# Straight expert code, and sums of squares for the q, k and xq norms as two fp32r products

### What does this kernel compute?

```python
def rmsnorm(x, g):
    xf = x.astype(jnp.float32)
    y = xf * lax.rsqrt(jnp.mean(xf * xf, axis=-1, keepdims=True) + EPS)
    return (y * g.astype(jnp.float32)).astype(x.dtype)
...
q = rmsnorm(q.reshape(B, S, N_ATT_HEADS, ATT_HEAD_DIM), q_g)       # dilated attention, k likewise
...
q = rmsnorm(xq.reshape(B, S, XATT_HEADS, XATT_HEAD_DIM), xq_g)     # memory attention
...
xe = jnp.take(t, idx, axis=0)                                      # 16 experts
hid = jax.nn.silu(jnp.einsum("ecd,edf->ecf", xe, w_gate)) * jnp.einsum("ecd,edf->ecf", xe, w_up)
ye = jnp.einsum("ecf,efd->ecd", hid, w_down) * gate[..., None].astype(h.dtype)
```

### Which lines change?

The expert loop is written out as straight code, and PE's wait ahead of the bodies for the columns of the top-k lists (which DVE makes) is taken out with its semaphore. For the q, k and xq segments ACT squares the segment twice, once into an fp32r tile and once into an fp32 one; DVE subtracts the first from the second into a low part, as the first thing of the next tick; PE sums the two with fp32r ones in two products, after MID + 2 = 4 slices of the next segment in place of 2. The memory's keys keep the one fp32 product.

```diff
...
     L_ = small("row_sum", 6)
     lnL = small("ln_sum", 6)
     rL = small("inv_sum", 6)
+    ones_r = small("ones_r", P, F32R)
+    pair_ones_r = small("pair_ones_r", P, F32R)
     nmax = small("neg_max", 6)
     lse = small("lse", 6)
     assert o <= 6400, o
...
     V = [at(f"V{i}", [P, 14, P], F32, W + 51200 + 7168 * i) for i in range(2)]
     vT = at("vT", [P, NT], F32, W + 65536)
     sq = [at(f"sq{i}", [P, 512], F32, W + 70656 + 2048 * i) for i in range(2)]
+    sqh = [at(f"sq_hi{i}", [P, 512], F32R, W + 21504 + 2048 * i) for i in range(2)]
+    sql = [at(f"sq_lo{i}", [P, 512], F32R, W + 25600 + 2048 * i) for i in range(2)]
     Pm = [at(f"Pm{i}", [P, 2, 256], F32, W + 74752 + 2048 * i) for i in range(3)]
     PT = [at(f"PT{i}", [P, 4, P], F32, W + 80896 + 2048 * i) for i in range(2)]
 
...
                     step(nc.vector.scalar_tensor_tensor(out[:], dwork[:, 0, 0:P], 1.0 / (mask + 1),
                                                         dwork[:, 2, 0:P], ALU.mult, ALU.add))
 
+            nc.vector.tensor_copy(ones_r[:], ones[:])
+            nc.vector.tensor_copy(pair_ones_r[:], pair_ones[:])
+
             for n in range(NM):
                 rows_normed(dve, n)
                 if n == 0:
...
     seg_done = sem("seg_done")
     seg_free = sem("seg_free")
     sq_ready = sem("sq_ready")
+    sq_parts = sem("sq_low_parts")
     ss_done = sem("ss_done")
     lnexp = sem("lnexp")
     sc_done = sem("scores_done")
...
     EXTRA = 14
     COMBINED = {3: (0,), 4: (1, 2)}
     MID = 2
+    MEM_NORMS = XH
     LATE = 6
     ticks = [dict(seg=s if s < NSEG else None, units=[], rounds=[], combine=[], amid=[], after=[])
              for s in range(NSEG + EXTRA)]
...
                     act.wait_ge(seg_done, s + 1)
                     if norm_no[s] >= 2:
                         act.wait_ge(seg_free, norm_segs[norm_no[s] - 2] + 1)
+                    if not sg["mem"]:
+                        nc.scalar.activation(sqh[norm_no[s] % 2][:, 0:sg["nt"]], bank[s % 3][:, 0:sg["nt"]], ACT.Square)
                     nc.scalar.activation(sq[norm_no[s] % 2][:, 0:sg["nt"]], bank[s % 3][:, 0:sg["nt"]],
                                          ACT.Square).then_inc(sq_ready, 1)
                 for what, v in tk["after"]:
...
                     ins = nc.vector.tensor_copy(V[m % 2][0:ln, i:i + b - a, :], src[0:ln, a:b, :])
                     a = b
                 ins.then_inc(s_vcp, 1)
+
+            def square_lo(s):
+                m, nt = norm_no[s], segs[s]["nt"]
+                dve.wait_ge(sq_ready, m + 1)
+                nc.vector.tensor_tensor(sql[m % 2][:, 0:nt], sq[m % 2][:, 0:nt], sqh[m % 2][:, 0:nt].bitcast(F32),
+                                        ALU.subtract).then_inc(sq_parts, 1)
 
             def finish(s):
 
...
             rows_normed(dve, NM)
             for t, tk in enumerate(ticks):
                 s = tk["seg"]
+                if t >= 1 and t - 1 in norm_no and not segs[t - 1]["mem"]:
+                    square_lo(t - 1)
                 units_steps(tk["amid"])
                 if t >= 1 and t - 1 < NSEG:
                     finish(t - 1)
...
                     pe.wait_ge(lnexp, 2 * m - 1)
                 if bc_before(s):
                     pe.wait_ge(c_bu, bc_before(s))
-                w = ones if sg["place"][0] in ("memk", "xq") else pair_ones
-                nc.tensor.matmul(misc[:, 0:sg["nt"]], w[:], sq[m % 2][:, 0:sg["nt"]], start=True,
+                if sg["mem"]:
+                    nc.tensor.matmul(misc[:, 0:sg["nt"]], ones[:], sq[m % 2][:, 0:sg["nt"]], start=True,
+                                     stop=True).then_inc(ss_done, 1)
+                    return
+                pe.wait_ge(sq_parts, m + 1 - MEM_NORMS)
+                w = ones_r if sg["place"][0] == "xq" else pair_ones_r
+                nc.tensor.matmul(misc[:, 0:sg["nt"]], w[:], sqh[m % 2][:, 0:sg["nt"]], start=True, stop=False)
+                nc.tensor.matmul(misc[:, 0:sg["nt"]], w[:], sql[m % 2][:, 0:sg["nt"]], start=False,
                                  stop=True).then_inc(ss_done, 1)
 
             def bc_before(s):
...
                     {"lse": lse_rows, "scores": scores, "transposes": transposes, "values": pv}[what](v)
 
             for t, tk in enumerate(ticks):
+                mid = MID + 2 * (t >= 1 and t - 1 in norm_no and not segs[t - 1]["mem"])
                 if tk["seg"] is not None:
-                    product(tk["seg"], range(MID))
+                    product(tk["seg"], range(mid))
                 if t >= 1 and t - 1 in norm_no:
                     square_sums(t - 1)
                 rows = ROW_TICKS.get(t, ())
...
                 two = len(tk["rounds"]) > 1 and tk["seg"] is not None
                 apart = two or len(rows) > 1 or t == 0
                 if apart:
-                    product(tk["seg"], range(MID, LATE))
+                    product(tk["seg"], range(mid, LATE))
                 if two:
                     v_round(rounds_done[0])
                     rounds_done[0] += 1
                 for n in rows[t > 0:]:
                     rows_transposed(pe, n, pair_bank, n)
                 if tk["seg"] is not None:
-                    product(tk["seg"], range(LATE if apart else MID, KD))
+                    product(tk["seg"], range(LATE if apart else mid, KD))
                 for _ in tk["rounds"][two:]:
                     v_round(rounds_done[0])
                     rounds_done[0] += 1
...
     first_index = sem("first_gather_index")
     tk_tr = sem("topk_transposed")
     packed = sem("prompt_rows_packed")
-    cols_ready = sem("topk_columns")
     lists_ready = sem("lists_reversed")
     prompt_tr = sem("prompt_lists_transposed")
     merging = sem("merge_step")
...
 
         for i in range(PACK):
             body(i, i, 0, i > 0, True)
-        with eng.Fori(1, GROUPS - 1) as g:
+        for g in range(1, GROUPS - 1):
             for i in range(PACK):
                 body(PACK * g + i, i, g, True, True)
         for i in range(PACK):
...
                 nc.vector.tensor_copy(idx_c[1][rows, :], bank[5][rows, k:NEXP:PACK])
             dve.wait_ge(prompt_tr, 2)
             nc.vector.tensor_copy(gates_c[1][:], bank[4][:, P:P + NEXP])
-            nc.vector.tensor_copy(idx_wc[:], bank[4][:, P + NEXP:P + 2 * NEXP]).then_inc(cols_ready, 1)
+            nc.vector.tensor_copy(idx_wc[:], bank[4][:, P + NEXP:P + 2 * NEXP])
 
             dve.wait_ge(e_lo_d, 1)
             lo(0, 0, 1)
...
                                           ident[0:NEXP, 0:NEXP])
             ins.then_inc(prompt_tr, 1)
             x_rows(0, pair_bank)
-            pe.wait_ge(cols_ready, 1)
             run_experts(pe, body)
 
     ctx.close()
```

### What does the profiler show before the change?

How to read it: one execution, slowest core, us unless ns; L and a number is a source line. 1 busy time by engine, 2 the same in 40 slices (tenths; PEclk the granted TensorE clock), 3 DMA queues, 4 the chain that set the end, 5 groups by cost and what they waited for, 6 DMA issues and landing times. The chain is left out here.

```text
span 2334.8 us, 34182 instructions
## 1 busy us (share of the span) xinstructions
PE 2239.1 (96%) x13633; PEld 1773.9 (76%) x13633; DVE 1085.4 (46%) x1494; ACT 907.2 (39%) x1416; POOL 486.8 (21%) x296
## 2 busy tenths in 40 slices
PE   7999999999999999999999999969999999999998
PEld 5877766666788888888887878857777776777775
DVE  5444445544532332000116453585666565665663
ACT  6434343434510001211112123335656565656563
POOL 0011110110300000000000001423554454455443
PEclk9999998999999999999999999979999999999999
DMA  6300000001011111222326566547887887788875
GB/s 198 109 28 28 19 28 19 19 19 55 1 46 36 36 37 58 82 81 82 97 71 200 166 198 207 173 161 267 318 303 275 303 321 257 294 296 315 300 282 167
DMA packets 192904, 347.38 MB, mean 149 GB/s; under 512 B 12929, under 2 KB 124289, under 8 KB 192257
## 3 DMA queue, kind: packets, MB, share of 16 engines
q1 hardware_dynamic: 181792, 314.02, 38.6%
q0 software_dynamic: 10368, 31.46, 4.7%
q10 hardware_dynamic: 608, 0.00, 0.0%
HBM read 302.46 MB, written 42.99 MB: 148 GB/s over the span
## 5 line engine op out<-in xcount | busy, mean ns | idle before, releaser
L2404 DVE TENSOR_TENSOR elo<-eraw,ehi 128x2048 fp32r<-128x2048 f32 x143 | 376.4, 2658 | 226.6 <-ACT ehi L2327 226.5
L2327 ACT ACTIVATE ehi<-eraw 128x2048 fp32r<-128x2048 f32 x189 | 358.7, 1923 | 186.6 <-DMA eraw<-in_w_eu 132.4
L2302 POOL TENSOR_TENSOR elo<-eraw,ehi 128x2048 fp32r<-128x2048 f32 x47 | 226.3, 4814 | 378.0 <-ACT ehi L2327 378.0
L2565 PE MATMUL bank_pair<-ehi,tokens_hi_lo 128*128 128x512 f32 x1024 | 285.3, 396 | 6.6 <-issue 6.6
L2565 PEld LDWEIGHTS bank_pair<-ehi,tokens_hi_lo 128*128 128x128 f32 x1024 | 191.6, 190 | 58.2 <-issue 19.8
L1400 PE MATMUL bank_pair<-hT_hi,whi 128*128 128x512 f32 (+1 forms) x576 | 204.0, 354 | 1.2 <-PEq L1190 1.2
L1401 PE MATMUL bank_pair<-hT_lo,whi 128*128 128x512 f32 (+1 forms) x576 | 204.0, 354 | 0.0
L1402 PE MATMUL bank_pair<-hT_hi,wlo 128*128 128x512 f32 (+1 forms) x576 | 203.7, 354 | 0.0
L981 PE MATMUL bank_pair<-hT_hi,whi 128*128 128x512 f32 (+1 forms) x528 | 202.0, 383 | 0.0
L982 PE MATMUL bank_pair<-hT_lo,whi 128*128 128x512 f32 (+1 forms) x528 | 189.2, 358 | 0.0
L983 PE MATMUL bank_pair<-hT_hi,wlo 128*128 128x512 f32 (+1 forms) x528 | 188.9, 358 | 0.0
(11 more groups left out here) (302 smaller groups left out, 4104.9 us busy)
## 6 DMA issues: line engine op xcount, KB each, us to landing
eraw<-in_w_eg SPq DMA_DIRECT2D x64, 1024.0 KB, 7.9
eraw<-in_w_eu SPq DMA_DIRECT2D x64, 1024.0 KB, 8.5
eraw<-in_w_ed SPq DMA_DIRECT2D x64, 1024.0 KB, 8.4
raw<-in_w_in SPq DMA_DIRECT2D x64, 512.0 KB, 4.2
scratch_g<-sig SPq DMA_DIRECT2D x24, 640.0 KB, 3.4
sig<-scratch_g SPq DMA_DIRECT2D x24, 512.0 KB, 3.6
wbr<-in_w_bc SPq DMA_DIRECT2D x16, 384.0 KB, 4.4
xt<-in_x SPq DMA_DIRECT2D x10, 512.0 KB, 4.3
```

The lines of the kernel that those rows point to most:

```text
L2302: nc.gpsimd.tensor_tensor(elo[jn % NES][:], eraw[raw_slot(i, jn)][:], ehi[jn % NES][:].bitcast(F32), ALU.subtract).then_inc(e_lo_p, 1)
L2327: nc.scalar.activation(ehi[j % NES][:], eraw[raw_slot(i, j)][:], ACT.Copy).then_inc(e_hi, 1)
L2404: nc.vector.tensor_tensor(elo[j % NES][:], eraw[raw_slot(i, j)][:], ehi[j % NES][:].bitcast(F32), ALU.subtract).then_inc(e_lo_d, 1)
L2565: ins = nc.tensor.matmul(sums[:, a, :], t, w[:, kk, 512 * a:512 * a + 512], start=(k == 0 and n == 0), stop=(k == KD - 1 and n == 2))
```

### What were the times without the change?

| | |
|---|---|
| time, median of 3 runs | 2335.91 us (2334.21 to 2337.07) |
| the profiled execution: its time / its span | 2336.5 us / 2334.8 us |
| PE busy | 2239.1 us (96% of the span) |
| DVE / ACT / POOL busy | 1085.4 / 907.2 / 486.8 us (46 / 39 / 21%) |
| stretch 200 to 400 us: PE / DVE / ACT busy, granted clock | 188.50 / 97.06 / 80.14 of 200.00 us, 0.96 |
| stretch 400 to 600 us: PE / DVE / ACT busy, granted clock | 185.33 / 94.67 / 80.52 of 200.00 us, 0.96 |
| stretch 1500 to 2330 us: PE / DVE / ACT / POOL busy, granted clock | 796.43 / 513.98 / 458.26 / 379.18 of 830.00 us, 0.98 |

### What did the forecast say?

PE was taken to bound both places. 16 us from the products, less 4.5 of waits, plus 7 from the loop gave 18 to 19 us less: 2317 us, 8 in 10 between 2308 and 2328.

### Did it help?

Change in run time: +0.42%.

The kernel became slower: 2346.81 us median of 5 runs (2339.58 to 2348.48) against 2334.72 us (2334.21 to 2337.07), a ratio of 1.0042 (taken over the executions; the two medians alone give 1.0052), 95% interval 1.003 to 1.0053. The forecast was 2317 us. The profiled execution is the fastest of the five, 2339.58 us with a span of 2337.9 us, so its trace shows 3.1 us of the 12 that the medians differ by; the rest is taken up with the second experiment.

A forecast was written before the change was run, and what follows sets the result against it.

The forecast's parts named there:

- What the products save: Sums of squares: two fp32r products replace one fp32 product, 0.40 us less in 32 segments, 0.20 in 16: 16 us.
- What the loop costs: Expert loop: straight code removes PE's idle time at the jump and the slower products behind it, 6.3 us, plus perhaps 1.
- The 1 us added for the loop's exit: End of the expert loop: straight code perhaps saves 1 us more there.
- What pays for it: Before the sums: the longer chain makes 16 ticks of 256 columns wait some 0.3 us longer each, 4 to 5 us.
- the other ticks: Ticks not of 256 columns: four slices of the next segment, 2.8 us at 512 columns, should hide the 2.1 us chain.
- The part that was sized: The 16 ticks of 256 columns: chain of 2.1 us against 1.4 us of cover, some 0.3 us wait each.
- the way to the other side: DVE's queue: subtraction behind earlier unit work, all 48 sums wait 0.7 us, 34 us back, about 2346 us; slower: 0.04.

The follow-up runs named there:

- the second experiment: The changed kernel with the expert loop put back, leaving the two-product sums (the wait for the top-k columns stays out): 2356.51 us, ratio 1.0071 against the kernel before.

### Why was the prediction wrong?

**Main cause.** PE waits 24.5 us, in 20 of the 48 segments, for a subtraction on DVE that the old sums did not need. With that subtraction and its wait taken out, and PE's products kept, the kernel took 2315.93 us in place of 2346.81. With the subtraction only moved ahead of DVE's combining work it took 2337.16.

**What the products save (forecast 16 us): held.** Two fp32r products of 512 columns hold PE for 0.46 us where one fp32 product held it for 0.86. With the subtraction and its wait taken out the kernel is 11.6 us faster than with straight code alone; the 4.4 us that this lacks of 16 were not traced to a cause.

**What the loop costs (forecast 7 us): held.** With straight code alone the kernel took 2327.5 us against 2335.82, 8.3 us less. In the trace the 4.96 us of idle time at the jump and the slow 48 products behind it (12.47 us, now 11.10) are gone, 6.3 us together. The 1 us added for the loop's exit shows in no row: the trace before has no gap there.

**What pays for it (forecast 4 to 5 us of waits): the step that failed.** The forecast added up the durations on the way from a segment's end to the sums, two squares and a subtraction, set them against the products of the next segment that cover them, and said that the other ticks should hide it since "ACT and DVE are under half busy there". What it put at nothing in its sum is the time that the subtraction spends in DVE's queue behind the work of the tick before: it began up to 10.5 us after the squares, behind 1.22 us of weight split or the whole combining of the head groups. Those waits are 12 and come to 19.9 us, the longest 5.63 us (the old sums waited 1.46 us there). Moving the subtraction ahead of the combining took 10 us off the waits. DVE's busy share, 106 us of the 200 from 400 to 600 us, says nothing of where in its queue an instruction stands.

The part that was sized came out by luck. A chain of 2.1 us over 1.4 us of cover leaves 0.7 us in each of the 16 ticks of 256 columns, 11 us, and not the 0.3 us that the forecast wrote. Measured are 0.57 us in 8 of them where DVE stood ready, 4.5 us: near the total forecast, but from half as many waits of twice the size.

The forecast named this queue as the way to the other side, and with it 2346 us, which is what was measured. That too is chance: it had 0.7 us at all 48 sums, 34 us, where the trace has 24.5 us in 20, most of it in a few long waits at places that the program shows, and the rest of the loss goes with the granted clock.

The Trainium skill, in "TensorE: Matmul & The Clock Gate", section "Architectural detail: the array is 16× 32×32, not 1× 128×128", says that ACT and DVE are strict FIFO, while PE can pull a weight load ahead. By that rule the subtraction cannot pass the combining, and the trace agrees: at the last segment the squares were ready at 601.50 us and the subtraction began at 609.24, when the combining was through.

**The sum.** For the profiled execution: 6.7 us gained in the expert stage, 16 by the products, 24.5 lost in waits, which makes 1.8 us slower; measured are 3.1 us (a span of 2337.9 against 2334.8). The medians differ by 9 us more, and the forecast had no term for that. It goes with the granted clock: 0.985 over the span of the traced execution, which is the fastest, and 0.977 to 0.979 in the other four, 6.7 to 8.9 us longer; the kernel before had 0.981 to 0.986 in 15 executions. In the run that kept the loop and had only the new sums, the same 24.5 us of waits stood beside a granted clock of 0.95 over the attention in place of 0.97, and its end came 7.3 us later. So the rest is put down to clock time; as no slower execution of the changed kernel was traced, that remains an inference, and why its clock is granted less stays open.

### What carries over to other kernels?

Before a step of another engine is put between two steps of the engine that bounds the kernel, look up what stands ahead of it in that engine's queue, tick by tick, and not only its duration and the engine's busy share. A saving of 0.4 us in each of many places is lost to waits of some microseconds in a few; an instruction whose result the bounding engine wants soon belongs ahead of long work whose result is wanted late. A jump back in a long loop can be priced from the chain: the idle piece at it, and the slower products behind it.

### What did the runs show of the hardware?

- At the one jump back over four expert bodies PE was idle for 5.11 us, 4.96 of them after DVE's low part of the next weights was done, then its 48 products took 12.47 us in place of 11.10. Written out, the kernel is 8.3 us faster. The Trainium skill's "Advanced Engine Details and Errata", section "Control Flow Timing", puts a branch at about 51 ns and a compare and branch at about 108 ns; what this loop lost is far more, so by the page's figures the branch itself would be a small part of it (an estimate). What PE waited for in these 5 us is not shown.
- Behind idle time PE was granted the lower clock: 0.50 in the 2.8 us after the 5.11 us at the jump, and 0.50 from 610.07 to 612 us, after the wait of 5.63 us at the last segment. At the jump this cost 1.37 us on top of the idle time.
- DVE's subtraction of 128x512 fp32 values took 0.68 to 0.69 us in all rows shown. The Trainium skill's "VectorE: DVE Perf Modes", section "The TRN2 errata — SBUF-src ops pay a fixed extra latency per instruction", has 0.691 us for that shape; the trace agrees.
- A second square of 512 columns on ACT moved the end of the squares by 0.49 us, not by its 0.60: the two overlap (319.07 and 319.56 us).
